# A decoder layer on 8 cores: constants made on the core, sub keys outside the weight ring, earlier counts, state rows by TensorE

## The edit

The load of the table cst is gone: identity, rotation, the block sums, the counting row and the distances are made by VectorE from ones and six lane columns that ride with vec. The sub keys are one transfer of 1 MB into a place of their own, which is that of the second adaLN accumulator, issued by SyncE ahead of the second half's query tiles. hbw is made by twelve matmuls with slices of the identity into four banks of PSUM and four copies by ScalarE, instead of twelve DMAs. The counts stand directly behind the first gate2 tile, and the other gate2 tiles are spread anew. On VectorE the lookups of the first four tokens stand ahead of work for the shared experts.

```diff
 STREAM = (("p1", KD // 2, 2 * (KVR + ROPE + HW)), ("p2", KD, 2 * HW + QR), ("uq", KQ // 2, 2 * MH * (HD + ROPE)),
           ("uk", 1, MH * KVR), ("uv", 1, KKV * HW), ("out", KD // 2, SLOT), ("pq_a", len(PQ_W), SLOT),
-          ("pq_b", 2, SLOT), ("sub_a", 1, PH * NK), ("pq_c", 2, SLOT), ("sub_b", 1, PH * NK), ("gate2", len(G2_W), SLOT))
-SOURCE = {"pq_a": ("pq", PQ_W), "pq_b": ("pq", (PQ_HALF, PQ_HALF + 1)), "sub_a": ("sub", (0,)),
-          "pq_c": ("pq", (PQ_HALF + 2, PQ_HALF + 3)), "sub_b": ("sub", (1,)), "gate2": ("gate2", G2_W)}
+          ("pq_b", PQ_HALF, SLOT), ("gate2", len(G2_W), SLOT))
+SOURCE = {"pq_a": ("pq", PQ_W), "pq_b": ("pq", tuple(range(PQ_HALF, 2 * PQ_HALF))), "gate2": ("gate2", G2_W)}
...
-def tables(core):
-
-    t = np.zeros((P, C_LOADED), np.float32)
-    t[:, C_ID:C_ID + P] = np.eye(P, dtype=np.float32)
-    half = ROPE // 2
-    for j in range(half):
-        t[half + j, C_ROT + j] = -1.0
-        t[j, C_ROT + half + j] = 1.0
-    t[:, C_SUM:C_SUM + P] = np.tile(np.eye(OWN, dtype=np.float32), (HS, HS))
-    t[:, C_IOTA:C_IOTA + PK] = np.arange(PK, dtype=np.float32)[None, :]
+def lanes(core):
+
+    t = np.zeros((P, V_ALL - V_LANE), np.float32)
     for h in range(MH):
         g, j = h // HS, h % HS
-        t[j * OWN:(j + 1) * OWN, C_SLOPE + g] = 2.0 ** (-(h + 1.0))
-    q = core * OWN + np.arange(OWN)[:, None]
-    t[:, C_SLOPE + 2] = np.arange(P, dtype=np.float32) - NK
-    t[:, C_SLOPE + 3] = dma_engine(np.arange(P))
-    t[:, C_SLOPE + 4] = dma_engine(np.arange(P) ^ (P // 2))
-    t[:, C_REL:C_REL + T] = np.tile((places(core)[None, :] - q).astype(np.float32), (HS, 1))
+        t[j * OWN:(j + 1) * OWN, g] = 2.0 ** (-(h + 1.0))
+    t[:, 2] = np.arange(P, dtype=np.float32) - NK
+    t[:, 3] = dma_engine(np.arange(P))
+    t[:, 4] = dma_engine(np.arange(P) ^ (P // 2))
+    t[:, 5] = T - OWN * core
     return t
...
+    sub = at("sub", 131072 + 8192, [P, 2, PH * NK])
...
-            sp.dma_start(cst[:, 0:C_LOADED], args["cst"]).then_inc(ld_cst, 16)
             sp.dma_start(turn[:, :, 1, :], args["turn"]).then_inc(ld_turn, 16)
             for m, (name, i, width) in enumerate(TILES):
+                if m == FIRST["pq_b"]:
+
+                    sp.wait_ge(mod_mm, 1 + G_SHIFT2)
+                    sp.dma_start(flat(sub[:, :, :]), args["w_sub"]).then_inc(ld_sub, 16)
                 if m >= WRING:
...
-            pool.wait_ge(w_used, END["pq_c"])
+            pool.wait_ge(w_used, END["pq_b"])
...
-            pe.wait_ge(ld_cst, 16)
+            pe.wait_ge(cst_ok, 1)
...
                 pe.wait_ge(pqt_ev, h + 1)
-                m = FIRST["sub_b" if h else "sub_a"]
-                w_wait(m)
+                pe.wait_ge(ld_sub, 16)
                 for c in range(2):
                     for j in range(HS):
                         n = 2 * j + c
-                        last = mm(ps[block_rows(j), h, c * NK:(c + 1) * NK], pqT[:, 2 * h + c, j, :], w_tile(m)[:, n * NK:(n + 1) * NK],
+                        last = mm(ps[block_rows(j), h, c * NK:(c + 1) * NK], pqT[:, 2 * h + c, j, :], sub[:, h, n * NK:(n + 1) * NK],
                                   start=True, stop=True)
-                last.then_inc(w_used, 1)
+                last.then_inc(key_mm, 1)
...
+            pe.wait_ge(hb_part, 3)
+            for j in range(HS):
+                for part in range(3):
+                    last = mm(ps[block_rows(part), HB_BANKS[j], :], ident_b[:, block_rows(j)], hb[:, part, :], start=True, stop=True)
+            last.then_inc(hb_mm, 1)
             query_tile(1, PQ_HALF + 3)
             query_turn(1)
...
             repeated(7, R_GATE2, stop=False)
-            gate2(1, 4, 0)
-
+            gate2(1)
 
             pe.wait_ge(tabs_ok, 1)
...
-            gate2(5)
+            gate2(4)
 
             pe.wait_ge(slots_ok, 2)
             for g in range(OWN // 4):
@@ -829,10 +830,10 @@
                     last = mm(ps[:, 4 + g % 3, (t % 4) * NK:(t % 4 + 1) * NK], oh1T[:, t, :], slots[:, :], start=True, stop=True)
                 last.then_inc(look_mm, 1)
                 if g == 2:
-                    gate2(2)
+                    gate2(0)
                 if g == 5:
-                    gate2(6)
-            gate2(3)
+                    gate2(5)
+            gate2(2)
...
-            pe.wait_ge(hb_ld, 16 * 3 * HS)
+            pe.wait_ge(hb_ld, HS)
             pe.wait_ge(look_used, OWN // 4)
             first_half(0)
-            gate2(7)
 
             pe.wait_ge(place_ok, ROW)
             for s in range(MULTI):
                 for k in range(ROW):
                     last = mm(ps[:, 0, 3 * s:3 * s + 3], place(k, s), found[:, k, :], start=k == 0, stop=k == ROW - 1)
             last.then_inc(cnt_mm, 1)
+            gate2(6, 3)
 
             pe.wait_ge(gw_ok, 1)
             for t in range(OWN):
                 c0 = (t % 16) * 3 * ROW
                 last = mm(ps[:, 5 + t // 16, c0:c0 + 3 * ROW], one_hot(oh1, t), gw[:, t, :], start=True, stop=True)
             last.then_inc(gam_mm, 1)
+            gate2(7)
             first_half(1)
...
-            act.wait_ge(hb_part, 3)
-            for part in range(3):
-                for j in range(HS):
-                    act.dma_start(hbw[block_rows(part), j * CB:(j + 1) * CB], hb[block_rows(j), part, :]).then_inc(hb_ld, 16)
-
             for h in range(HR):
-                act.wait_ge(w_used, END["pq_c" if h else "pq_a"])
+                if h == 1:
+                    act.wait_ge(hb_mm, 1)
+                    for j in range(HS):
+                        fn(hbw[:, j * CB:(j + 1) * CB], ps[0:3 * OWN, HB_BANKS[j], :], ACT.Copy).then_inc(hb_ld, 1)
+                act.wait_ge(w_used, END["pq_b" if h else "pq_a"])
                 fn(stage[:, 2 * h * P:2 * (h + 1) * P], ps[:, (4, 2)[h], 0:2 * P], ACT.Copy).then_inc(pq_ev, 1)
                 act.wait_ge(pqt_mm, h + 1)
                 fn(pqT[:, 2 * h:2 * (h + 1), :, :].rearrange("p c j t -> p (c j t)"), ps[:, 5 + h, 2 * h * P:2 * (h + 1) * P],
                    ACT.Copy).then_inc(pqt_ev, 1)
-                act.wait_ge(w_used, END["sub_b" if h else "sub_a"])
+                act.wait_ge(key_mm, h + 1)
...
+            rel, past = cst[:, C_REL:C_REL + T], cst[:, C_BIAS[0]:C_BIAS[0] + T]
+            lane, turning, half = vec[:, V_LANE + 2:V_LANE + 3], vec[:, V_LANE + 5:V_LANE + 6], ROPE // 2
+            link(nc.vector.tensor_tensor_scan(rel[:, 0:P], ones[:, :], ones[:, :], -1.0, ALU.mult, ALU.add))
+            ts(rel[:, P:T], rel[:, 0:P], float(P), None, ALU.add)
+            copy(iota, rel[:, 0:PK])
+            link(ts(ident, rel[:, 0:P], lane, float(NK), ALU.subtract, ALU.is_equal))
+            link(rsum_of(same[:, 0:OWN], ident.rearrange("p (j t) -> p t j", j=HS), AX))
+            copy(same[:, OWN:P].rearrange("p (j t) -> p j t", j=HS - 1), same[:, 0:OWN].unsqueeze(1).to_broadcast([P, HS - 1, OWN]))
+            copy(rot[:, half:ROPE], ident[0:ROPE, 0:half])
+            link(stt(past[:, 0:OWN], same[:, 0:OWN], 1.0, rel[:, 0:OWN], ALU.mult, ALU.mult, accum_out=of_block))
+            link(ts(past, rel, turning, -float(T), ALU.is_ge, ALU.mult))
+            link(stt(rel, rel, of_block, past, ALU.subtract, ALU.add))
+            ts(rot[:, 0:half], ident[0:ROPE, half:ROPE], -1.0, None, ALU.mult).then_inc(cst_ok, 1)
             dve.wait_ge(c_ok, 1)
             ada(0, 2)
...
-            for g in range(OWN // 4):
-                dve.wait_ge(look_mm, g + 1)
-                for t in range(4 * g, 4 * g + 4):
-                    ins = stt(looked[:, t, :], ps[:, 4 + g % 3, (t % 4) * NK:(t % 4 + 1) * NK], 1.0, one_hot(oh2, t),
-                              ALU.mult, ALU.mult, accum_out=slot[:, t:t + 1])
-                ins.then_inc(look_used, 1)
-                if 4 * g + 4 == SOON:
-                    own_indices(0, SOON)
-            own_indices(SOON, OWN)
+            def lookups(lo, hi):
+
+                for g in range(lo // 4, hi // 4):
+                    dve.wait_ge(look_mm, g + 1)
+                    for t in range(4 * g, 4 * g + 4):
+                        ins = stt(looked[:, t, :], ps[:, 4 + g % 3, (t % 4) * NK:(t % 4 + 1) * NK], 1.0, one_hot(oh2, t),
+                                  ALU.mult, ALU.mult, accum_out=slot[:, t:t + 1])
+                    ins.then_inc(look_used, 1)
+                own_indices(lo, hi)
+
+            lookups(0, SOON)
...
+            lookups(SOON, OWN)
...
-        maps.append({**shared, "cst": tables(core), "turn": turns(core),
+        maps.append({**shared, "vec": np.ascontiguousarray(np.concatenate([vec, lanes(core)], 1)), "turn": turns(core),
```

More of the change, by code:

```diff
@@ L73 @@
 AHEAD = 2
+HB_BANKS = (1, 3, 6, 7)
 F32 = mybir.dt.float32
@@ L93 @@
 C_ALL = C_PICK + R_ALL * OWN
-V_C, V_B, V_PM, V_Q, V_KV, V_ATT, V_ALL = 0, 16, 48, 64, 70, 74, 90
+V_C, V_B, V_PM, V_Q, V_KV, V_ATT, V_LANE, V_ALL = 0, 16, 48, 64, 70, 74, 90, 96
 STREAM = (("p1", KD // 2, 2 * (KVR + ROPE + HW)), ("p2", KD, 2 * HW + QR), ("uq", KQ // 2, 2 * MH * (HD + ROPE)),
```

(67 more changed lines are left out.)

## What the kernel has to compute

```python
def apply_rope(x, cos, sin): ...                      # rotates the two halves of 64 channels
cs = jax.nn.silu(c)
mod = (cs @ w_ada + b_ada).reshape(B, 6, 1, 2048)     # shift1 scale1 gate1 shift2 scale2 gate2
h = rmsnorm(x, g_pre_mix) * (1.0 + scale1) + shift1
q_lat, kv_lat, k_rope, mq, mk, mv = split(h @ w_in)
o = concat([rmsnorm(mla_group(...), g_out_mla), rmsnorm(moba_group(...), g_out_moba)])
x = x + gate1 * rmsnorm(o @ w_out, g_post_mix)
h2 = rmsnorm(x, g_pre_ffn) * (1.0 + scale2) + shift2
# peer(h2): 8 heads, 2 lists of 128 sub keys each, 128*128 experts, 16 of them per head and token
q = (h2 @ w_q).reshape(T, 8, 2, 128)
s1 = einsum('thd,hnd->thn', q[:, :, 0], sub_k1); s2 = einsum('thd,hnd->thn', q[:, :, 1], sub_k2)
v1, i1 = top_k(s1, 16); v2, i2 = top_k(s2, 16)
top, slot = top_k((v1[..., :, None] + v2[..., None, :]).reshape(T, 8, 256), 16)
ids = take_along_axis((i1[..., :, None] * 128 + i2[..., None, :]).reshape(T, 8, 256), slot)
a = gelu(einsum('cd,ckd->ck', h2, u_tab[ids])) * softmax(top)
y2 = einsum('ck,ckd->cd', a, v_tab[ids])
x = x + gate2 * rmsnorm(y2, g_post_ffn)
```

## The kernel as it stood

| | us |
|---|---|
| time before, median of 3 runs (724.35 to 725.78) | 724.77 |
| the profiled execution's own time | 730.99 |
| its span, slowest core | 729.2 |
| PE busy | 479.5 |
| VectorE busy | 351.5 |
| ScalarE busy | 88.0 |
| GpSimd busy | 63.1 |

### One profiled run, no edit

One profiled execution on the slowest core, in us unless ns is written; L12 is line 12 of the kernel. 1 busy time (PEld: TensorE's weight loads), 2 busy tenths in 40 slices (PEclk: granted clock), 3 DMA queues, 4 the chain that ended last, 5 costly groups with the idle time before them and its releaser, 6 DMA issues.

```text
span 729.2 us, 6321 instructions; the slowest of 8 cores (723.3 to 729.2 us)
## 1 busy us (share of the span) xinstructions
PE 479.5 (66%) x2565; PEld 221.7 (30%) x2565; DVE 351.5 (48%) x563; ACT 88.0 (12%) x200; POOL 63.1 (9%) x86
## 2 busy tenths in 40 slices
PE   1403999598966665656467677556477676767885
PEld 1303777476522221222015311222132222122211
DVE  0734955565534451942613740216658733434464
ACT  3101010101200000002112100101020121122212
POOL 0000100000000000000000000000022212112230
PEclk9855999798998888888657778756687878578877
DMA  8999999999999999999999999999999999999994
GB/s 258 340 342 338 333 339 337 345 339 339 342 340 339 341 343 341 340 337 351 341 345 338 340 339 344 348 326 335 335 336 318 341 344 341 344 338 341 334 335 160
DMA packets 21210, 242.60 MB, mean 333 GB/s; under 512 B 3928, under 2 KB 4696, under 8 KB 5080
## 3 DMA queue, kind: packets, MB, share of 16 engines
q0 software_dynamic: 11808, 142.44, 57.3%
q1 hardware_dynamic: 7920, 90.75, 37.0%
q10 hardware_dynamic: 1454, 9.02, 3.6%
HBM read 260.59 MB, written 0.26 MB: 358 GB/s over the span
## 4 chain that ended last, share of the span: by engine, by line
DMA 74%; PE 14%; DVE 6%; issue 2%; another core or an unknown queue 2%; POOL 1%; ACT 1%; POOLq 0%; ACTq 0%; DVEq 0%
DMA wring<-w_p 17%; DMA ring<-w_ada 16%; DMA rows<-experts,idx 11%; DMA wring<-w_out 9%; DMA wring<-w_uk 5%; DMA wring<-w_pq 5%; DMA rows<-experts,idx_m 5%; DMA wring<-w_gate 3%; DVE acc L1135 3%; DMA rows<-experts,idx_s 3%; PE ps L529 2%; PE ps L516 2%; PE ps L934 2%; DVE rows L1434 1%
## 5 line engine op out<-in xcount | busy, mean ns | idle before, releaser
L1135 DVE SCALAR_TENSOR_TENSOR acc<-ring,small,acc 128x1024 f32<-128x1024 f32 (+1 forms) x105 | 182.8, 1741 | 100.0 <-DMA ring<-w_ada 96.6
L529 PE MATMUL ps<-wring,hT 128*128 128x512 f32 x128 | 77.3, 761 | 51.4 <-DMA wring<-w_p 50.6
L1434 DVE SCALAR_TENSOR_TENSOR rows<-rows,ps 128x1024 f32<-128x1024 f32 x64 | 75.4, 1218 | 34.7 <-DMA rows<-experts,idx 32.0
L854 PE MATMUL ps<-hbw,sel 96*128 96x512 bf16 x128 | 48.1, 483 | 32.0 <-DVE rows L1434 30.9
L516 PE MATMUL ps<-hT,wring 128*128 128x256 f32 x256 | 60.0, 387 | 0.0
L529 PEld LDWEIGHTS ps<-wring,hT 128*128 128x128 f32 x128 | 29.7, 243 | 98.6 <-DMA wring<-w_p 61.9
L516 PEld LDWEIGHTS ps<-hT,wring 128*128 128x128 f32 x256 | 47.7, 192 | 12.7 <-issue 6.9
L424 POOL DMA_DIRECT2D ring<-w_ada x36 | 19.2, 533 | 341.2 <-DVE acc L1135 341.2
L511 PE MATMUL ps<-hT,wring 128*128 128x256 f32 x128 | 37.4, 445 | 14.5 <-ACT hT L983 14.5
L934 PE MATMUL ps<-rows,mixw 128*32 128x512 f32 x256 | 42.6, 769 | 2.7 <-DMA rows<-experts,idx_s 1.1
L438 POOL DMA_INDIRECT rows<-experts,idx x27 | 26.8, 992 | 123.4 <-PE ps L934 77.6
(11 more groups left out here) (305 smaller groups left out, 456.3 us busy)
## 6 DMA issues: line engine op xcount, KB each, us to landing
ring<-w_ada POOLq DMA_DIRECT2D x36, 2048.0 KB, 32.4
wring<-w_p SPq DMA_DIRECT2D x16, 1408.0 KB, 34.0
wring<-w_out SPq DMA_DIRECT2D x8, 2048.0 KB, 22.4
wring<-w_pq SPq DMA_DIRECT2D x7, 2048.0 KB, 18.6
wring<-w_p SPq DMA_DIRECT2D x8, 1600.0 KB, 28.4
wring<-w_gate SPq DMA_DIRECT2D x5, 2048.0 KB, 30.1
ring<-w_ada ACTq DMA_DIRECT2D x4, 2048.0 KB, 32.5
ring<-w_gate POOLq DMA_DIRECT2D x3, 2048.0 KB, 24.4
```

Of the source, the lines that this page charges most:

```text
L529: mm(ps[:, n, :], hT[:, k, t * P:(t + 1) * P], w_tile(m)[:, c * 512:(c + 1) * 512], start=k == 0, stop=k == KD - 1)
L854: last = mm(ps[:, 1 + 2 * hf + n, :], sel[:, t, :], hbw[:, c0:c0 + CB], start=True, stop=True)
L1135: ins = stt(a, src, cs[:, k:k + 1], a, ALU.mult, ALU.add)
L1434: stt(half, half, 1.0, flat(ps[:, 1 + 2 * hf:3 + 2 * hf, :]), ALU.mult, ALU.mult, accum_out=dots[:, i, hf:hf + 1]).then_inc(u_dot, 1)
```

## Measured

The edit cost 1.3% of the run time.

The changed kernel took 734.21 us (median of 4 runs, 733.28 to 737.97), the kernel before 725.09 us (median of 4). The ratio is 1.0126, with a 95% interval of 1.0099 to 1.0153: slower by 9.1 us.

What follows compares the result with a forecast made beforehand. The prediction took the kernel to be bound by its DMA engines at about 340 GB/s. 724.8 - 2.1 (constants and copies) - 0.5 (earlier counts) = 722.2 us; likeliest 722.5 us, range 719.8 to 725.6 us.

Steps and rivals of the forecast that it cites:

- At that rate the constants are 0.91 us.: SyncE's queue: dropping the 300 KB load of constants saves 0.91 us at 2.97 us per MB.
- I count 0: Twelve VectorE operations before the first adaLN tile, and matmuls and copies among query tiles, hide behind load waits: 0 us.
- The gain from the twelve copies of the split state hb that went and from the earlier counts: Dropping 384 KB of copies from hb to hbw saves 1.17 us; counts behind one gate tile recover 0.5 us.
- the forecast's three terms: DMA time saved: constants' load 0.91 us, copies to hbw 1.17 us, earlier counts 0.5 us.
- The dips that the prediction named: Around the counts: DMA share 0.87 for 5 us, later 303 GB/s; worth 0.65 and 0.5 us, about half recovered.
- The first gather was to be issued some 5 us earlier: At the counts: two gate tiles took 6.00 us directly ahead; moving them issues the first gathers some 5 us earlier.
- The feared way to slower: Gate tiles 6, 3, 7 used later, gather queue short for 4 us, near 727 us; slower by over 0.2%: chance 0.13.

Runs made afterwards that it cites:

- the tables alone: Kernel before with only the constants made by VectorE and their load gone; sub keys, hbw and gate tiles as before: 734.93 us, ratio 1.0119.

## Looking back

### Why the prediction was wrong

**The main cause.** The kernel became 9.1 us slower (725.09 to 734.21 us) because, with the load of the constants gone from SyncE's queue, the first weight tiles moved up in it and the adaLN tiles of ScalarE's queue came later. The fourth adaLN tile, behind which PE can use its first weight tile, was used at 73.5 us where it had been used at 59.8 us, and until then few transfers could be issued, as the places of both rings were taken. From 70 to 90 us the slowest core moved 3.0 MB less than before, 8.9 us of transfer at 340 GB/s. With this part of the change alone, the constants made by VectorE and their load gone, the kernel before took 734.93 us against 725.79 us. With an idle load of 64 KB in 128 pieces put back in the old place, the changed kernel took 723.89 us. With no load added, and SyncE's first weight tile issued only when the second adaLN tile had landed, it took 724.49 us.

**The step that failed: "At that rate the constants are 0.91 us."** The load of the constants, 300 KB, was counted by its bytes, as time taken from full DMA engines, and its removal as a gain. Removing it cost 9.1 us, ten times as much and the other way. It stood in SyncE's queue between the input x and the first weight tiles, in 128 pieces, and held that queue for 8.0 us. While its pieces took turns with the 16 KB pieces of ScalarE's queue, the adaLN tiles moved ahead. With the load gone, the weight tiles, the first of which PE used at 70.0 us in the kernel before, took that share. The prediction read the average rate of 340 GB/s and did not ask which of two concurrent transfers would be needed first, nor whether the change could open a gap.

The Trainium skill, "DMA: Bandwidth & Descriptors", section "Queues, rings and completion order", says that each DMA engine goes round the queues that have work for it and drains a whole packet, typically some 9 to 17 descriptors, before it switches. That the queues alternate agrees with these runs. The size of a turn does not. In turns of nine pieces or more, the eight short pieces that each engine had of the 64 KB load would have gone one behind the other. In the trace they went one for one with the 16 KB pieces of the other queue: 17 and 17 pieces from 11 to 12 us, 18 and 18 from 12 to 13 us. The 32 pieces of 8 KB, two for each engine, held their queue for 2.5 us, where a turn of nine 16 KB pieces of the other queue would take 6.9 us, an estimate from the 0.77 us of one. The measurement decides: here a turn was one piece.

**"I count 0" for the twelve operations on VectorE ahead of the first adaLN tile.** This held. They ran from 12.6 to 15.6 us, ahead of the first adaLN tile at 19.2 us. With them in place and the first weight tile held back, the kernel took 724.49 us. The matmuls and copies that PE and ScalarE got were not tried alone.

**The gain from the twelve copies of the split state hb that went and from the earlier counts, 1.17 and 0.5 us.** Not shown, and not told apart. With all parts of the change, and a load of 64 KB in place of the 300 KB of constants, the kernel was faster than the one before by 0.25% (0.13 to 0.38%), which is 1.8 us (0.9 to 2.8). The prediction's terms make 1.17 + 0.5 + 0.7 us for the 236 KB less at 2.97 us per MB, 2.4 us, inside that interval. But where the constants' load was gone with nothing in its place, the rest of the change shows no gain: a ratio of 1.0119 (1.0098 to 1.0139) for the tables alone, 1.0126 (1.0099 to 1.0153) for all parts. And with the first weight tile held back, which also changes the order of arrival, the changed kernel gained 1.5 us (0.7 to 2.2) where the forecast's three terms make 2.6 us. The dips that the prediction named did close: 315 and 303 GB/s became 341 and 346. The first gather was to be issued some 5 us earlier. With the 64 KB load it was issued at 527.2 us where it had been 541.0 us before, 13.7 us earlier. That step was undersized, and it did not bring 13.7 us of time.

**The feared way to slower: gate tiles used later, gathers 5 to 7 issued some 10 us late, 727 us.** It was the wrong way. With the 64 KB load these gathers were issued at 549, 551 and 554 us, where the kernel before had issued them at 553, 555 and 562 us, and the transfers kept 338 to 351 GB/s between 540 and 560 us. A pause of 12.2 us did come ahead of gather 5, but no window of 5 us within it was under 336 GB/s. The time did end on the side of slower, and beyond the range of 719.8 to 725.6 us. The mechanism lay at the other end of the kernel and was not among the ways considered.

### What to carry to other kernels

When several queues are full at once, a small load in one of them also holds back what stands behind it. Before it is removed or moved, ask which transfer then moves up, which one falls behind, and which of them the first consumer waits for; the landing times tell, the average rate does not. Where the order of arrival matters, it can be set by issuing the less urgent stream behind a wait: one wait took the changed kernel to 724.49 us. And a kernel that is bound by its transfers still loses time when its rings are full of data that nobody can use yet: 168 GB/s in one slice of 18.3 us, where 325 and 337 stand beside it.

### What the runs showed of the hardware

- Full queues shared the DMA engines by piece, not by byte. With three of them full, from 40 to 60 us of the kernel after, they moved 167, 165 and 164 pieces, and 2.47, 2.44 and 1.89 MB.
- A load's cost to the others behind it in its queue went by its number of pieces: 6.0 us for 128 pieces of 512 bytes, 8.0 us for 128 pieces of 2.4 KB, 2.5 us for 32 pieces of 8 KB, while another queue moved 16 KB pieces.
- The cores of one execution suffered differently. In the profiled execution of the kernel after, the fourth adaLN tile was used at 73.5 us on core 0 and at 65.2 us on core 2, and their spans were 731.9 and 724.3 us. Why the cores differ was not tried, and stays open.
